# A product-key top-k whose query halves sit in banks of their own and whose first eight experts are looked up first

## The edit

The query's two heads are evicted, transposed, evicted and multiplied one after the other, into banks of their own, and the scores of a head are copied by ScalarE on their own. The ids of the first head are found in two parts of eight, and the gathers wait for 8, 16 and 32 ids. The comparison, the product and the sum of the id lookup each treat both coordinates in one operation.

```diff
-            pe.wait_ge(qrow_ok, 3)
-            for m in range(4):
-                last = nc.tensor.transpose(ps[:, 1, m * P:(m + 1) * P], prow[:, m * P:(m + 1) * P], ident)
-            last.then_inc(qt_done, 1)
+            for l in range(2):
+                pe.wait_ge(qrow_ok, 3 + l)
+                for i in range(2):
+                    m = 2 * l + i
+                    last = nc.tensor.transpose(ps[:, 1 + l, i * P:(i + 1) * P], prow[:, m * P:(m + 1) * P], ident)
+                last.then_inc(qt_done, 1)
             pe.wait_ge(late_in, 96)
-            pe.wait_ge(qrow_ok, 4)
-            for m in range(4):
-                for s in range(HPC):
-                    last = nc.tensor.matmul(ps[s * OWN:(s + 1) * OWN, 7, m * NKEY:(m + 1) * NKEY], qhv[:, m, s * OWN:(s + 1) * OWN], keysT[:, 4 * s + m, :],
-                                            start=True, stop=True, tile_position=(0, s * OWN))
-            last.then_inc(sc_done, 1)
+            for l in range(2):
+                pe.wait_ge(qrow_ok, 3 + 2 + l)
+                for i in range(2):
+                    m = 2 * l + i
+                    for s in range(HPC):
+                        last = nc.tensor.matmul(ps[s * OWN:(s + 1) * OWN, 7 - l, i * NKEY:(i + 1) * NKEY], qhv[:, m, s * OWN:(s + 1) * OWN],
+                                                keysT[:, 4 * s + m, :], start=True, stop=True, tile_position=(0, s * OWN))
+                last.then_inc(sc_done, 1)
...
-            act.wait_ge(sc_done, 1)
-            nc.scalar.activation(scs, ps[:, 7, :], ACT.Copy).then_inc(sc_ok, 1)
+            for l in range(2):
+                act.wait_ge(sc_done, l + 1)
+                nc.scalar.activation(scs[:, 2 * l * NKEY:(2 * l + 2) * NKEY], ps[:, 7 - l, 0:2 * NKEY], ACT.Copy).then_inc(sc_ok, 1)
...
+            READY = (0, 8, PK)
             for n in range(4 * PK):
-                if n < 2 * PK and n % PK == 0:
-                    pool.wait_ge(ids_ok, n // PK + 1)
+                if n in READY:
+                    pool.wait_ge(ids_ok, READY.index(n) + 1)
...
-            nc.vector.tensor_copy(prow, ps[:, 0, :]).then_inc(qrow_ok, 1)
-            dve.wait_ge(qt_done, 3)
-            nc.vector.tensor_copy(qhT, ps[:, 1, :]).then_inc(qrow_ok, 1)
+            for l in range(2):
+                nc.vector.tensor_copy(prow[:, l * 2 * P:(l + 1) * 2 * P], ps[:, 0, l * 2 * P:(l + 1) * 2 * P]).then_inc(qrow_ok, 1)
+            for l in range(2):
+                dve.wait_ge(qt_done, 3 + l)
+                nc.vector.tensor_copy(qhT[:, l * 2 * P:(l + 1) * 2 * P], ps[:, 1 + l, 0:2 * P]).then_inc(qrow_ok, 1)
...
+            def expert_ids(l, first, n):
+                ks = slice(first, first + n)
+                nc.vector.tensor_scalar(pav[:, l, ks], topu[:, l, ks], 4, None, ALU.logical_shift_right)
+                dlink(dve, nc.vector.tensor_scalar(pbv[:, l, ks], topu[:, l, ks], PK - 1, None, ALU.bitwise_and))
+                nc.vector.tensor_copy(slotv[:, 0, l, ks], pav[:, l, ks])
+                dlink(dve, nc.vector.tensor_copy(slotv[:, 1, l, ks], pbv[:, l, ks]))
+                same = eqv[:, :, 0:n, :]
+                dlink(dve, nc.vector.tensor_tensor(same, bcast(slotv[:, :, l, ks].unsqueeze(3), 2, n, PK),
+                                                   bcast(con("iota").unsqueeze(1).unsqueeze(1), 2, n, PK), ALU.is_equal))
+                dlink(dve, nc.vector.tensor_tensor(same, same, bcast(kfv[:, 2 * l:2 * l + 2, :].unsqueeze(2), 2, n, PK), ALU.mult))
+                dlink(dve, nc.vector.tensor_reduce(ixv[:, :, l, ks], same, AX.X, ALU.add))
+                nc.vector.scalar_tensor_tensor(ids[:, PK * l + first:PK * l + first + n], ixv[:, 0, l, ks], float(NKEY), ixv[:, 1, l, ks],
+                                               ALU.mult, ALU.add).then_inc(ids_ok, 1)
...
-                top16((l,), candv, v3(cand2, PK * PK), topv, topu)
...
-                for a in range(2):
-                    dlink(dve, nc.vector.tensor_tensor(eqv[:, a], bcast(slotv[:, a, l, :].unsqueeze(2), PK, PK),
-                                                       bcast(con("iota").unsqueeze(1), PK, PK), ALU.is_equal))
-                    dlink(dve, nc.vector.tensor_tensor(eqv[:, a], eqv[:, a], bcast(kfv[:, 2 * l + a, :].unsqueeze(1), PK, PK), ALU.mult))
-                    dlink(dve, nc.vector.tensor_reduce(ixv[:, a, l, :], eqv[:, a], AX.X, ALU.add))
-                nc.vector.scalar_tensor_tensor(ids[:, PK * l:PK * (l + 1)], ixv[:, 0, l, :], float(NKEY), ixv[:, 1, l, :], ALU.mult,
-                                               ALU.add).then_inc(ids_ok, 1)
+                if l == 0:
+                    spare = v3(cand2, PK * PK)[:, 0, :]
+                    dlink(dve, nc.vector.max(topv[:, 0, 0:8], candv[:, 0, :]))
+                    dlink(dve, nc.vector.max_index(topu[:, 0, 0:8], topv[:, 0, 0:8], candv[:, 0, :]))
+                    expert_ids(0, 0, 8)
+                    dlink(dve, nc.vector.match_replace(spare, topv[:, 0, 0:8], candv[:, 0, :], -3.0e38))
+                    dlink(dve, nc.vector.max(topv[:, 0, 8:16], spare))
+                    dlink(dve, nc.vector.max_index(topu[:, 0, 8:16], topv[:, 0, 8:16], spare))
+                    expert_ids(0, 8, 8)
+                else:
+                    top16((l,), candv, v3(cand2, PK * PK), topv, topu)
+                    expert_ids(l, 0, PK)
```

More of the change, by code:

```diff
@@ L2206, in _ @@
             slotv, ixv = slot.rearrange("p (a l k) -> p a l k", a=2, l=2), ix.rearrange("p (a l k) -> p a l k", a=2, l=2)
-            dve.wait_ge(sc_ok, 1)
+            def expert_ids(l, first, n):
[11 more added lines that the diff above has]
+                                               ALU.mult, ALU.add).then_inc(ids_ok, 1)
             for l in range(2):
+                dve.wait_ge(sc_ok, l + 1)
                 top16((2 * l, 2 * l + 1), v3(scs, NKEY), v3(scs2, NKEY), tvv, tiu)
```

## The program it belongs to

```python
def _peer(x, w_query, sub_keys, u_emb, v_emb):       # 8 heads, 128 keys, top 16
    qh = (xb @ w_query).reshape(tb, PEER_HEADS, 2, PEER_HALF)
    scores = jnp.einsum('thpc,hpnc->thpn', qh, keys32)
    val, idx = lax.top_k(scores, PEER_TOPK)
    cand = (val[:, :, 0, :, None] + val[:, :, 1, None, :]).reshape(tb, PEER_HEADS, PEER_TOPK * PEER_TOPK)
    cand_id = (idx[:, :, 0, :, None] * N_KEYS + idx[:, :, 1, None, :]).reshape(tb, PEER_HEADS, PEER_TOPK * PEER_TOPK)
    top_s, pos = lax.top_k(cand, PEER_TOPK)
    ids = jnp.take_along_axis(cand_id, pos, axis=-1).reshape(tb, PEER_HEADS * PEER_TOPK)
    gate = jax.nn.softmax(top_s, axis=-1).reshape(tb, PEER_HEADS * PEER_TOPK)
    act = jax.nn.gelu(jnp.einsum('ted,td->te', u_emb[ids], xb), approximate=False)
    return jnp.einsum('te,ted->td', gate * act, v_emb[ids])
```

## Baseline

| | us |
|---|---|
| time, median of 3 runs | 1023.26 (1022.12 to 1028.02) |
| time of the profiled execution | 1026.44 |
| its span on the slowest core (core 3) | 1024.6 |
| spans of the eight cores | 1012.6 to 1024.6 |
| VectorE busy in the span | 689.8 (67%) |
| GpSimd busy in the span | 114.4 (11%) |

### One profiled run, no edit

One profiled execution on the slowest core, in us unless ns is written; L12 is line 12 of the kernel. 1 busy time (PEld: TensorE's weight loads), 2 busy tenths in 40 slices (PEclk: granted clock), 3 DMA queues, 4 the chain that ended last, 5 costly groups with the idle time before them and its releaser, 6 DMA issues.

```text
span 1024.6 us, 14065 instructions; the slowest of 8 cores (1012.6 to 1024.6 us)
## 1 busy us (share of the span) xinstructions
PE 850.7 (83%) x5544; PEld 706.5 (69%) x5544; DVE 689.8 (67%) x1187; ACT 467.3 (46%) x819; POOL 114.4 (11%) x119
## 2 busy tenths in 40 slices
PE   5999999999999989889999999999999997610000
PEld 4877578999999889657668899999978763200000
DVE  4586447877777888755335777777778554188777
ACT  4454346555555556775545655555564534010000
POOL 0000000000000017300000000000000001038780
PEclk8899999999999999999899999999999996665555
DMA  8355024555555526262005566666653339539995
GB/s 274 109 189 165 33 88 136 184 187 187 186 185 186 185 83 185 83 206 62 1 1 168 198 185 187 186 185 189 186 194 108 125 112 315 196 120 323 336 320 217
DMA packets 48194, 173.22 MB, mean 169 GB/s; under 512 B 5520, under 2 KB 6672, under 8 KB 47744
## 3 DMA queue, kind: packets, MB, share of 16 engines
q1 hardware_dynamic: 36528, 129.85, 40.2%
q0 software_dynamic: 10800, 39.33, 11.5%
q10 hardware_dynamic: 800, 3.14, 0.9%
HBM read 171.12 MB, written 0.13 MB: 167 GB/s over the span
## 4 chain that ended last, share of the span: by engine, by line
PE 64%; DVE 14%; POOL 7%; ACT 7%; DMA 5%; issue 3%; POOLq 0%; SPq 0%; ACTq 0%; DVEq 0%
PE ps L605 11%; PE ps L592 10%; PE ps L593 10%; PE ps L594 10%; PE ps L629 9%; POOL arena L1684 7%; DVE ring_lo L572 3%; DMA ring<-stream 3%; DMA arena<-peer_v,ids 2%; PE ps L1287 1%; ACT ps L1431 1%; PE ps L1058 1%; PE ps L1032 1%; PE ps L858 1%; PE ps L1038 1%
## 5 line engine op out<-in xcount | busy, mean ns | idle before, releaser
L592 PE MATMUL ps<-ffn_x_hi,ffn_hi 128*128 128x256 f32 x704 | 198.4, 282 | 2.2 <-DVE ffn_x_lo L471 2.2
L593 PE MATMUL ps<-ffn_x_lo,ffn_hi 128*128 128x256 f32 x704 | 198.5, 282 | 0.0
L594 PE MATMUL ps<-ffn_x_hi,ring_lo 128*128 128x256 f32 x704 | 198.3, 282 | 0.0
L572 DVE TENSOR_TENSOR ring_lo<-ring,ffn_hi 128x1024 fp32r<-128x1024 f32 x132 | 157.5, 1221 | 0.0
L565 ACT ACTIVATE ffn_hi<-ring 128x1024 fp32r<-128x1024 f32 x132 | 138.8, 1055 | 38.8 <-PE ps L605 38.8
L592 PEld LDWEIGHTS ps<-ffn_x_hi,ffn_hi 128*128 128x128 f32 x704 | 133.2, 189 | 4.7 <-issue 3.0
L593 PEld LDWEIGHTS ps<-ffn_x_lo,ffn_hi 128*128 128x128 f32 x704 | 132.7, 188 | 1.8
L594 PEld LDWEIGHTS ps<-ffn_x_hi,ring_lo 128*128 128x128 f32 x704 | 133.1, 189 | 0.0
L1338 ACT ACTIVATE arena<-ps,prm 128x256 f32<-128x256 f32 x88 | 50.0, 568 | 136.7 <-PE ps L594 136.5
L572 DVE TENSOR_TENSOR ring_lo<-ring,early_hi 128x1024 fp32r<-128x1024 f32 x53 | 69.1, 1310 | 45.2 <-ACT early_hi L565 45.0
L1312 PE MATMUL ps<-x,cst 128*32 128x256 f32 x16 | 1.9, 634 | 116.8 <-DVE x L2256 116.8
(11 more groups left out here) (531 smaller groups left out, 1930.1 us busy)
## 6 DMA issues: line engine op xcount, KB each, us to landing
ring<-stream SPq DMA_DIRECT2D x241, 512.0 KB, 4.1
arena<-stream POOLq DMA_DIRECT2D x8, 512.0 KB, 8.1
prm<-params SPq DMA_DIRECT2D x1, 1124.0 KB, 13.8
cst<-consts SPq DMA_DIRECT2D x1, 1033.0 KB, 16.9
x<-x_in ACTq DMA_DIRECT2D x2, 512.0 KB, 5.2
arena<-keys ACTq DMA_DIRECT2D x1, 1024.0 KB, 8.4
early<-stream POOLq DMA_DIRECT2D x2, 512.0 KB, 17.8
arena<-arena SPq DMA_DIRECT2D x4, 128.0 KB, 3.8
```

Of the source, the lines that this page charges most:

```text
L572: nc.vector.tensor_tensor(ring_lo[:, n % RING, :], ring[:, n % RING, :], W_HI[name][tile % HI].bitcast(F32), ALU.subtract).then_inc(lo_ok, 1)
L592: nc.tensor.matmul(ps[:, bank, 0:width], w_hi[:, c, :], x_hi[:, c, :], start=(c == 0), stop=False)
L593: nc.tensor.matmul(ps[:, bank, 0:width], w_hi[:, c, :], x_lo[:, c, :], start=False, stop=False)
L594: last = nc.tensor.matmul(ps[:, bank, 0:width], w_lo[:, c, :], x_hi[:, c, :], start=False, stop=(c == KC - 1))
```

## Expected

The prediction took the stretch as bound by the gathers' delivery, started by the first ids. Savings of 1.4, about 1.4 and about 1.35 us made 4.15 us; 1023.26 less 4.15 gave 1019.1 us, within 1016.3 to 1022.8 us.

## Timing with the edit

Run time stayed within half a per cent, down by 0.4%.

| | before | after |
|---|---|---|
| median of 20 runs, us | 1028.03 | 1023.3 |
| ratio after to before, 95% interval | | 0.996 (0.9945 to 0.9976) |
| span of the profiled execution, slowest core, us | 1024.6 (core 3) | 1020.2 (core 1) |
| spans of the eight cores, us | 1012.6 to 1024.6 | 1010.3 to 1020.2 |

The ratio leaves out the slow runs, one of before (1077.29 us) and two of after (1058.0 and 1086.16 us, each with one die at a lower granted clock). The 19 runs of before that remain lie between 1022.1 and 1032.0 us with a mean of 1026.7 us, so 0.996 is 4.1 us less, with 2.5 to 5.6 us for the interval. The kernel became faster by 0.4%.

What follows compares the result with a forecast made beforehand.

Steps and rivals of the forecast that it cites:

- The gain: On the way to the first gather: two stretches get shorter, 4.15 us together.
- the halves: First eviction of the query to first search, 4.04 us: with overlapping halves the first half arrives about 1.4 us sooner.
- the second eight experts' search leaving the way: Candidates' search to first gather: removal of the first eight, second search and second position lookup drop out, about 1.4 us.
- the second coordinate's operations folding into the first's: Candidates' search to first gather: three wide operations handle both coordinates at once, still 256 elements, saving about 1.35 us.
- One for one: Chain of 64 gathers: an earlier start of the first gather should move the rest almost equally.
- 1023.26 less 4.15: Whole kernel: time before, 1023.26 us, minus the 4.15 us saved ahead of the first gather, giving 1019.1 us.
- The other side: Gathers started earlier and more densely: spacing 1.55 instead of 1.41 us, adding 8.8 us, near 1028 us; slower had chance 0.06.
- VectorE's part: Id lookup on VectorE: second eight ids cost some 2 us more, but its first products start no later than now.
- The waits: VectorE's products in the gather stretch: from 933.24 us on VectorE mostly waits for rows.
- delivery: Chain of 64 gathers, 63 spacings of 1.41 us: the gathers' arrival bounds the stretch, and the first ids set its start.

## Review

### Why the prediction was right in the gain and wrong in the time

**The gain, right.** The prediction added 1.4 us from the halves, 1.4 us from the second eight experts' search leaving the way, and 1.35 us from the second coordinate's operations folding into the first's: 4.15 us to the first gather. The traces show 4.18 us on the slowest cores: 1.40 us up to the first search, 1.40 us from the search of the candidates to the first wide comparison and 1.38 us for the folded operations. The ratio of 0.996 is 4.1 us, with 2.5 to 5.6 us for the interval.

**One for one, right, and shown.** The main cause of the measured outcome is that the first gather starts 4.19 us sooner (13.61 to 9.42 us after the last query product) while the stretch from it to the last product keeps its length (111.07 us before, 111.28 us after, means of eight cores). With all of the changed work kept, and only the first gather made to wait for 16 ids instead of 8, 3.53 us, the time went back to 0.9997 of the kernel before. With a wait for all 32 ids, 12.08 us, it went to 1.0086, about 13 us more than the changed kernel.

**The time, wrong: the step "1023.26 less 4.15".** The prediction took the median of three runs, 1023.26 us, as the level of before, and gave a range of 1016.3 to 1022.8 us. Twenty runs of the same kernel have a median of 1028.03 us, and without the one at 1077.29 us a mean of 1026.7 us: the three runs included two of the three fastest. So the mis-sized term is the level, by 3.4 us. 1026.7 less 4.15 would have been 1022.6 us; 1023.3 us were measured. The profiled execution of the kernel before had taken 1026.44 us, a sign that 1023.26 us was low. The three runs themselves reached from 1022.12 to 1028.02 us, wider than the gain, and the range had to be as wide upwards as that. The cores reach the changed part up to 14 us apart in one execution (882.6 to 896.6 us), and the time is that of the slowest, so part of the scatter arises ahead of anything the change does.

**The chances.** The prediction gave 0.62 to no change, 0.32 to faster and 0.06 to slower, without saying how small a gain still counts as no change. Its own 4.15 us are 0.4%, and so is the measured gain, whose interval (0.2 to 0.6%) leaves out no gain at all.

**The other side, didn't come.** The fear was that earlier gathers would be spaced more widely, 1.55 us instead of 1.41 us, and cost 8.8 us. The mean spacing of the eight cores is 1.47 us before and 1.46 us after (first to last gather, 92.74 and 92.29 us, by 63).

**VectorE's part, right in the sum.** That its first products would start no later holds: 22.48 us after the last query product, 1.40 us sooner. The prediction put the second eight ids at some 2 us more for VectorE. The second head's search starts 12.60 us after the last query product; with the query in halves but the lookup of before it was 11.86 us, and before the change 13.25 us. So finding the first head's ids in two parts cost 0.74 us net of its folded operations, and the second head's own folded lookup gave them back, since the first product comes at 22.48 us with the halves alone as well.

**The waits, read too strongly.** The prediction said that VectorE mostly waits for rows from 933.24 us on. Many of its products do wait for a row there, but from 933.24 to 1005 us VectorE was busy for 53.18 of 71.76 us (core 3, before the change).

**What the prediction left undivided.** It called the limit "delivery" and didn't say whether that is the bytes or their issue. With half of the bytes in each gather the kernel took 1021.95 us (0.995 of before), not the 17 us less than the changed kernel that were expected if the bytes alone set the pace. On four cores the issue of the gathers, slowed beside VectorE's products to 1.60 us each on core 0, took the bytes' place: the last row landed 3.61 instead of 13.12 us after its issue there, but the gathers took 4.9 us longer to issue. On two cores VectorE's own pace set the end; what held the last two isn't known, and on core 5 it was hardly a missing row: the first product held up there read a row whose gather was issued 13.66 us earlier. The one-for-one shift doesn't rest on this: it was shown by holding up the first gather alone.

### What to carry to other kernels

When a long chain of transfers of fixed length hangs on one result, find the least that its first link needs and compute that first; here the first eight of 32 ids were enough, and the others could be found while the first gathers ran. The test for it is cheap: hold up the first link alone and see whether the end moves as far. Take the gain from the durations ahead of that link, but take the level from as many runs as the scatter demands, and set the range by the scatter where it is larger than the gain.

### What the runs showed of the hardware

A gather's issue on GpSimd takes 0.94 us at its shortest and 1.99 us beside back-to-back products of VectorE that read two tensors in SBUF (core 0, gathers of half the bytes). On core 1 of the kernel after the two go in step instead for the first products, a gather and a product every 1.21 us, and the product's row grows from 1.22 to 1.28 us. The Trainium skill, in "SBUF — State Buffer", section "Who interferes with whom", says that a VectorE instruction with two SBUF inputs contends with a GpSimd instruction that reads SBUF. The kernel keeps the gather's ids there, and the trace of core 0 agrees, with 0.94 against 1.99 us; no run here shows what the two contend for.

The even cores space their gathers by 1.54 us and the odd ones by 1.41 us before the change, by 1.52 and 1.41 us after it. Of that, 0.03 us is the pause between two gathers, 0.30 us on the even and 0.27 us on the odd cores. No run here says why.

With the gathers of 512 KB running on all eight cores, a core moved 319 to 334 GB/s at a DMA share of 0.99 or 1.00 (kernel after, 945 to 990 us). The Trainium skill, in "HBM Reference", section "Specifications (TRN2)", gives about 358 GB/s for a core when both cores of a pair stream; the trace stays 7 to 11% below. With half of the bytes a gather lands far sooner. The DMA issues of core 0 in the kernel after (tensors, queue, operation, count, median us from issue to landing):

```profile
arena<-peer_v,ids POOLq DMA_INDIRECT x32, 11.9
```

The same row of core 0 with half of the bytes:

```profile
arena<-peer_v,ids POOLq DMA_INDIRECT x32, 3.8
```

The median falls from 11.9 to 3.8 us, although that core issues them no more densely (a mean spacing of 1.60 against 1.53 us). We read the difference as the wait behind earlier gathers.
